# Inverse norms of layer 0 computed from rows loaded a second time and passed through DRAM

**Trace summary.** The page is one execution under the profiler, slowest core; times in us unless marked ns, Lnnn a source line. Parts: engine busy times, 40 slices in busy tenths (PEclk is TensorE's granted clock), DMA queues, the critical chain, the costliest instruction groups (busy, mean ns, idle before and its releaser), DMA issues.

```text
span 934.4 us, 15972 instructions; the slowest of 8 cores (931.3 to 934.4 us)
## 1 busy us (share of the span) xinstructions
PE 913.8 (98%) x4552; PEld 432.2 (46%) x4642; DVE 582.9 (62%) x988; ACT 407.0 (44%) x922; POOL 411.8 (44%) x380
## 2 busy tenths in 40 slices
PE   7989999999999999999999999999999999999997
PEld 4544444444444444444444444444444444444443
DVE  3566787958858686786845455464554644655436
ACT  4253555555564545534345343334324243243323
POOL 5343436453553544435544453443534425434341
PEclk9999999999999999999999999999999999999999
DMA  9998343946566252446979635233333334231142
GB/s 187 179 206 234 114 113 113 135 86 196 108 148 165 91 136 91 124 108 135 205 169 201 159 113 124 71 133 113 114 112 123 104 91 142 85 135 46 56 149 113
DMA packets 65526, 122.12 MB, mean 131 GB/s; under 512 B 13456, under 2 KB 42640, under 8 KB 65440
## 3 DMA queue, kind: packets, MB, share of 16 engines
q1 hardware_dynamic: 59968, 104.08, 39.6%
q0 software_dynamic: 5328, 16.91, 11.6%
q10 hardware_dynamic: 144, 0.10, 0.0%
HBM read 104.39 MB, written 33.57 MB: 148 GB/s over the span
## 4 chain that ended last, share of the span: by engine, by line
PE 89%; DMA 4%; issue 2%; DVE 2%; ACT 1%; POOL 1%; DVEq 0%; SPq 0%; ACTq 0%; POOLq 0%
PE psG L508 53%; PE psO L674 21%; PE psG L624 12%; DMA Win<-win 3%; DMA ring<-x 2%; PE psG L637 2%; PE psG L655 1%; DVE tmpw L914 1%; PE psO L655 1%; ACT xs L727 1%; POOL small L1073 0%; ACT xs L701 0%; DVE hT L848 0%; ACT xs L734 0%; DVE hT L868 0%
## 5 line engine op out<-in xcount | busy, mean ns | idle before, releaser
L508 PE MATMUL psG<-hT,Win 128*128 128x512 bf16 (+1 forms) x2534 | 565.5, 376 | 4.1 <-DVE hT L868 0.4
L508 PEld LDWEIGHTS psG<-hT,Win 128*128 128x128 bf16 x2592 | 250.5, 98 | 284.7 <-issue 5.0
L1134 POOL TENSOR_TENSOR ring<-ring,tmpo 128x1024 f32<-128x1024 f32 x59 | 143.8, 2438 | 80.6 <-DVE tmpo L1029 78.5
L814 ACT ACTIVATE tmpo<-psO 128x1024 f32<-128x1024 f32 x59 | 60.3, 1022 | 141.8 <-PE psO L674 141.8
L674 PE MATMUL psO<-Wout,yT 128*128 128x512 bf16 x503 | 115.1, 379 | 0.6
L624 PE MATMUL psG<-Wv,hT 128*128 128x512 bf16 x502 | 112.6, 379 | 0.7
L1116 POOL TENSOR_TENSOR small<-small 128x1 f32<-128x1 f32 x59 | 40.1, 680 | 158.1 <-DVE small L1022 158.1
L776 ACT ACTIVATE vbuf<-psG,small 128x512 bf16<-128x512 f32 x64 | 46.3, 773 | 127.1 <-DVE small L952 127.1
L1111 POOL TENSOR_TENSOR yT<-tmpa,tmps 128x512 bf16<-128x512 f32 x64 | 80.7, 1270 | 41.1 <-DVE tmps L958 40.7
L674 PE MATMUL psO<-Win,yT 128*128 128x512 bf16 x421 | 97.1, 379 | 0.6
L727 ACT ACTIVATE xs<-ring,small 128x256 bf16<-128x256 f32 x224 | 93.4, 498 | 3.5 <-POOL small L1073 3.5
(11 more groups left out here) (100 smaller groups left out, 778.9 us busy)
## 6 DMA issues: line engine op xcount, KB each, us to landing
ring<-x SPq DMA_DIRECT2D x72, 512.0 KB, 6.0
ring<-x SPq DMA_DIRECT2D x224, 128.0 KB, 3.8
x<-ring SPq DMA_DIRECT2D x32, 512.0 KB, 4.5
out<-ring SPq DMA_DIRECT2D x31, 512.0 KB, 2.8
Win<-win POOLq DMA_DIRECT2D x8, 512.0 KB, 13.1
Win<-winz POOLq DMA_DIRECT2D x8, 512.0 KB, 14.6
Wout<-wout POOLq DMA_DIRECT2D x4, 512.0 KB, 25.1
Wv<-winv POOLq DMA_DIRECT2D x4, 512.0 KB, 14.0
```

The lines of the kernel that those rows point to most:

```text
L508: i = e.matmul(out=dst, lhsT=Win[:, slot, dk, :], rhs=rhs[:, dk, :], start=(dk == 0), stop=(dk == 7))
L814: e.activation(out=tmpo[nOut[s] % 2][:, :], in_=pso(k, j), func=AF.Square, scale=RD, accum_out=c_pss(k, j)).then_inc(a_po, 1)
L1134: e.tensor_tensor(out=x_in[:, :], in0=x_in[:, :], in1=tmpo[n % 2][:, :], op=ALU.add).then_inc(g_add, 1)
```

**Starting point.**

- time, median of 3 runs: 936.22 us (935.31 to 939.56)
- the profiled execution: 935.92 us
- its span, slowest core: 934.4 us (cores 931.3 to 934.4)
- TensorE busy: 913.8 us, 98%
- VectorE, ScalarE, GpSimd busy: 582.9, 407.0, 411.8 us (62%, 44%, 44%)
- DMA: 122.12 MB, mean 131 GB/s
- a permuted piece of a row, issue to landing: 3.8 us
- a whole row, issue to landing: 6.0 us
- chain that ended last: TensorE 89%, DMA 4%

**Task.**

```python
def rmsnorm(x, g):
    xf = x.astype(jnp.float32)
    y = xf * lax.rsqrt(jnp.mean(xf * xf, axis=-1, keepdims=True) + EPS)
    return (y * g.astype(jnp.float32)).astype(x.dtype)

def even_layer(h, w_in, conv_w, pool_w, pool_scale, w_out):
    proj = h @ w_in
    xa, gb, gc, za, xp, zp = jnp.split(
        proj, np.cumsum([A_WIDTH] * 4 + [B_WIDTH]).tolist(), axis=-1)
    ya = short_gated_conv(xa, gb, gc, conv_w) * jax.nn.silu(za)
    yb = multiscale_pool(xp, pool_w, pool_scale) * jax.nn.silu(zp)
    return jnp.concatenate([ya, yb], axis=-1) @ w_out

def reference(...):
    for i in range(DEPTH):
        h = rmsnorm(x, pre_norm[i])
        ...                      # m = even_layer or odd_layer of h
        x = x + rmsnorm(m, post_norm[i])
    return x
```

**Modification.** For tiles 3 to 7 the four squares with accumulation over the permuted pieces, the ssum product on TensorE, VectorE's epsilon and GpSimd's power of 8 columns go. In their place ScalarE loads each row block of 128 tokens a second time, unpermuted, into half of vbuf (ldn; two buffers, the next load issued behind the square of the one before), squares it in place with one accumulation (sqx), GpSimd adds epsilon and takes the power for the tile's four columns (rx), SyncE stores them to DRAM (xst), and ScalarE issues four loads that bring them back permuted (xld) in the following tile, ahead of the scaling. Tile 2 keeps the old way. The squares of layer 0's results (sqn) go to a buffer of their own. For the last row block, epsilon is added once the second of three sums is there, and the products of the second and third piece with the gain come behind the sum of the norm.

```diff
             st += head
-            st += [("A", k, 0)] + nxt(("sq", 0), ("sq", 1))
+            st += [("A", k, 0)] + ahead(("xld", 0), m=n) + square(0) + square(1)
             st += [("B", k, 0)] + prv(("out", 0)) + end + nxt(("ssum", 0), ("var", 0)) + prv(("pvar", 0)) + [("conv", k, 0)]
...
-            st += prv(("out", 1), ("pvar", 1)) + own(0) + done[0:1] + nxt(("sq", 2)) + prv(("pst", 1)) + mid2 + done[1:]
+            st += prv(("out", 1), ("pvar", 1)) + own(0) + done[0:1] + square(2) + prv(("pst", 1)) + mid2 + done[1:]
...
-            st += [("B", k, 1)] + nxt(("sq", 3), ("tr", 0))
+            st += [("B", k, 1)] + square(3) + nxt(("tr", 0))
...
-            st += prv(("pst", 2)) + mid3 + nxt(("pre", 2), ("pre", 3)) + [("B", k, 2)]
+            st += ahead(("rx", 0)) + prv(("pst", 2)) + mid3 + ahead(("xst", 0)) + nxt(("pre", 2), ("pre", 3)) + [("B", k, 2)]
...
+        def ahead(*kinds, m=k + 2):
+            return [(kind, m, i) for kind, i in kinds if NPE < m < NT]
+
+        def square(u, m=k + 2):
+            more = ("ldn", m, u + 2) if u < 2 else ("ldn", m + 1, u - 2)
+            return ([("sqx", m, u)] + [more] * (more[1] < NT)) if NPE < m < NT else []
...
+    xn_d = dt("xn", [NT, 128, 4], F32, kind="Internal").ap()
...
+        junk = sb("junk", [128, D], BF16)
...
+        nat = lambda u: vbuf[:, 2 * (u % 2):2 * (u % 2) + 2, :].rearrange("p t e -> p (t e)").bitcast(F32)
...
+                if kind == "xst":
+                    e.wait_ge(g_xr, nRx["rx", k, 0])
+                    e.dma_start(out=xn_d[k, :, :], in_=c_xr(k)).then_inc(s_xst[par(k)], 16)
...
+                elif kind == "ldn":
+
+                    if nSqx["sqx", k, j] > 2:
+                        e.wait_ge(a_sqx, nSqx["sqx", k, j] - 2)
+                    else:
+                        e.wait_ge(p_tr, nTr["tr", -1, 0])
+                        e.wait_ge(s_ident, 1)
+                    e.dma_start(out=nat(j), in_=x_d[k * T + j * 128:k * T + j * 128 + 128, :]).then_inc(s_nat[j % 2], 16)
+                elif kind == "xld":
+                    e.wait_ge(s_xst[par(k)], 16 * nXn(k))
+                    e.wait_ge(a_xs, nPre["pre", k - 2, 3])
+                    if k - 2 < NPE:
+                        e.wait_ge(g_xs, 4)
+                    for a in range(4):
+                        e.dma_start(out=c_r(k, 0, 16)[32 * a:32 * a + 32, :].rearrange("j (g u) -> j g u", g=4),
+                                    in_=xn_d[k, :, :].rearrange("(g j) u -> j g u", j=32)
+                                    ).then_inc(s_xld[par(k)], 16)
+                elif kind == "sqx":
+
+                    e.wait_ge(s_nat[j % 2], 16 * ((k - NPE - 1) * 2 + j // 2 + 1))
+                    if k >= NPE + 3:
+                        e.wait_ge(g_xr, nRx["rx", k - 2, 0])
+                    e.activation(out=nat(j), in_=nat(j), func=AF.Square, scale=RD,
+                                 accum_out=c_xss(k, j)).then_inc(a_sqx, 1)
                 elif kind == "sqn":
 
                     e.wait_ge(g_add, nOut["out", k, j])
-                    if nSqn[s] > 4:
-                        e.wait_ge(a_sqn, nSqn[s] - 4)
+                    if nSqn[s] > 1:
+                        e.wait_ge(a_sqn, nSqn[s] - 1)
...
-                    if k < NT:
+                    if k <= NPE:
                         e.wait_ge(g_r, nVar[var_of(k, j)])
                     else:
                         e.wait_ge(*loaded("ldp", k, j))
-                        e.wait_ge(s_rld[par(k)], 64 * ((k - NT) // 2 + 1))
+                        if k < NT:
+                            e.wait_ge(s_xld[par(k)], 64 * nXn(k))
+                        else:
+                            e.wait_ge(s_rld[par(k)], 64 * ((k - NT) // 2 + 1))
...
-                    for i, (lo, hi) in enumerate(pieces(f)[:-1]):
-                        e.wait_ge(a_fin, nFin(f, i))
-                        e.tensor_tensor(out=tmp[:, lo:hi], in0=ps_piece(k, j, i), in1=gpo[:, l, lo:hi],
-                                        op=ALU.mult).then_inc(d_fmul, 1)
+                    lo, hi = pieces(f)[0]
+                    e.wait_ge(a_fin, nFin(f, 0))
+                    e.tensor_tensor(out=tmp[:, lo:hi], in0=ps_piece(k, j, 0), in1=gpo[:, l, lo:hi],
+                                    op=ALU.mult).then_inc(d_fmul, 1)
+                    e.wait_ge(a_fin, nFin(f, last - 1))
                     e.tensor_scalar(out=c_ft(k, j), in0=c_fs(k, j, 0), scalar1=c_fs(k, j, 1) if last == 2 else 0.0,
                                     scalar2=EPS, op0=ALU.add, op1=ALU.add).then_inc(d_fsum, 1)
                     e.wait_ge(a_fin, nFin(f, last))
                     e.wait_ge(d_fsum, f + 1)
                     e.tensor_scalar(out=c_pv(k, j), in0=c_fs(k, j, last), scalar1=c_ft(k, j), scalar2=None,
                                     op0=ALU.add).then_inc(d_fv, 1)
-                    lo, hi = pieces(f)[last]
-                    e.tensor_tensor(out=tmp[:, lo:hi], in0=ps_piece(k, j, last), in1=gpo[:, l, lo:hi],
-                                    op=ALU.mult).then_inc(d_fmul, 1)
+                    for i in range(1, last + 1):
+                        lo, hi = pieces(f)[i]
+                        e.tensor_tensor(out=tmp[:, lo:hi], in0=ps_piece(k, j, i), in1=gpo[:, l, lo:hi],
+                                        op=ALU.mult).then_inc(d_fmul, 1)
...
+                elif kind == "rx":
+                    xss = small[:, 370 + par(k) * 8:374 + par(k) * 8]
+                    e.wait_ge(a_sqx, nSqx["sqx", k, 3])
+                    e.tensor_scalar(out=xss, in0=xss, scalar1=EPS, scalar2=0.0, op0=ALU.add,
+                                    op1=ALU.add).then_inc(g_xeps, 1)
+                    e.wait_ge(g_xeps, nRx[s])
+                    if k >= NPE + 3:
+                        e.wait_ge(s_xst[par(k)], 16 * (nXn(k) - 1))
+                    e.tensor_tensor(out=c_xr(k), in0=xss, in1=neghalf(4), op=ALU.pow).then_inc(g_xr, 1)
```

More of the change, by code:

```diff
@@ L63, in nxt @@
             return [] if last else [(kind, n, i) for kind, i in kinds
-                                    if n < NT or kind not in ("sq", "ssum", "var")]
+                                    if n <= NPE or kind not in ("sq", "ssum", "var")]
+        def ahead(*kinds, m=k + 2):
[3 more added lines that the diff above has]
+            return ([("sqx", m, u)] + [more] * (more[1] < NT)) if NPE < m < NT else []
         def own(u, q=p):
@@ L109, in _order @@
             st += [("A", k, 0), ("B", k, 0), ("out", p, 0), ("pvar", p, 0), ("conv", k, 0), ("pst", p, 0)] + mid1
-            st += [("A", k, 1)] + nxt(("sq", 0), ("sq", 1)) + [("conv", k, 1), ("out", p, 1), ("pvar", p, 1)] + own(0)
+            st += [("A", k, 1)] + nxt(("sq", 0), ("sq", 1)) + ahead(("ldn", 0), ("ldn", 1)) + [("conv", k, 1), ("out", p, 1), ("pvar", p, 1)] + own(0) + square(0)
             st += [("pst", p, 1)] + mid2 + [("B", k, 1)] + nxt(("ssum", 0), ("var", 0), ("sq", 2))
-            st += [("A", k, 2)] + nxt(("sq", 3), ("pre", 0), ("pre", 1)) + [("out", p, 2), ("pvar", p, 2)] + own(1) + [("conv", k, 2)]
+            st += [("A", k, 2)] + nxt(("sq", 3), ("pre", 0), ("pre", 1)) + square(1) + [("out", p, 2), ("pvar", p, 2)] + own(1) + square(2) + [("conv", k, 2)]
             st += [("pst", p, 2)] + mid3 + nxt(("tr", 0)) + [("B", k, 2)] + nxt(("ssum", 1), ("var", 1), ("tr", 1))
             st += [("A", k, 3)] + nxt(("pre", 2), ("pre", 3), ("tr", 2), ("tr", 3), ("gm", 0))
-            st += [("out", p, 3), ("pvar", p, 3), ("conv", k, 3)] + own(2) + [("pst", p, 3), ("B", k, 3)]
+            st += square(3) + [("out", p, 3), ("pvar", p, 3), ("conv", k, 3)] + ahead(("rx", 0)) + own(2) + [("pst", p, 3), ("B", k, 3)] + ahead(("xst", 0))
         elif layer_of(k) == 0:
             st += head
-            st += [("A", k, 0)] + nxt(("sq", 0), ("sq", 1))
+            st += [("A", k, 0)] + ahead(("xld", 0), m=n) + square(0) + square(1)
             st += [("B", k, 0)] + prv(("out", 0)) + end + nxt(("ssum", 0), ("var", 0)) + prv(("pvar", 0)) + [("conv", k, 0)]
@@ L251, in build_nc @@
         identb = sb("identb", [128, 128], BF16)
-        small = sb("small", [128, 370], F32)
+        junk = sb("junk", [128, D], BF16)
+        small = sb("small", [128, 386], F32)
         psG = [ps(f"psG{i}", [128, 2 * 512], F32) for i in range(3)]
@@ L269, in build_nc @@
         s_rst, s_rld = [[sem(f"{n}{i}") for i in range(2)] for n in ("norms_stored", "norms_in")]
+        s_nat, s_xst, s_xld = [[sem(f"{n}{i}") for i in range(2)] for n in ("rows_in", "row_norms_stored", "row_norms_in")]
+        a_sqx, g_xeps, g_xr = [sem(n) for n in ("act_x_sq", "pool_x_eps", "pool_x_r")]
         a_sqn, g_neps, g_rn = [sem(n) for n in ("act_row_sq", "pool_row_eps", "pool_row_r")]
@@ L318, in build_nc @@
         c_nss = lambda k, u: small[:, 354 + par(k) * 8 + u:355 + par(k) * 8 + u]
-        sq_to = lambda k, u: vbuf[:, u, :] if (k, u) < (NT - 2, 3) else xpbuf[u][:, 0:512].bitcast(BF16)
```

(28 more changed lines are left out.)

**After the run.** The kernel now needs 1.8% more time.

| | before | after |
|---|---|---|
| time, median of 6 runs | 935.84 us | 952.94 us |
| ratio | | 1.0181 (95%: 1.0164 to 1.0198) |
| spans of the cores, profiled execution | 931.3 to 934.4 us | 935.1 to 953.1 us |
| TensorE's idle time before its groups, 75 to 880 us, over 0.45 us each | none on any core | 4.9 to 17.8 us, by core |
| start of the first layer-1 V matmul, core 4 | 456.5 us | 476.7 us |

The kernel became slower by 1.8%. One execution of the six of each kernel was in a slower state (1064.88 and 1124.89 us; in the latter one die was granted 0.82 to 0.84 of the full clock), and the ratio leaves it out. The whole delay is there when layer 1 begins (20.2 us on core 4, 19.8 us at its end). The time is the slowest core's, and the cores, within 3.1 us of each other before, now lie 18 us apart; which core is the slowest differs from one execution to the next.

A forecast was written before the change was run, and what follows sets the result against it. The prediction took TensorE to bound the kernel where the change acts. From 936.2 us it took 2.0 us for ten block products and 0.3 us at the end, giving 933.9; it predicted 934.0 us, range 931.5 to 937.0.

The forecast's parts named there:

- TensorE bounds; only what leaves its stream or makes it wait moves the end: From 180 us on, projection matmuls had 1.0 us idle before them in 300 us; ScalarE, GpSimd and VectorE have slack.
- The ten block products give back 1.5 to 2.8 us, I take 2.0: TensorE, tiles 3 to 7, two products each: roughly 0.15 us apiece, at most 0.28; 2.0 us taken as gain.
- ScalarE does less: ScalarE's squares for a row: four of 405 ns become one of 1047 ns, 0.57 us less.
- A row is asked for two squares ahead, so I count no wait: Second row loads, 20 x 0.5 MB, and four small loads a tile: a row lands in 4 to 6 us; no wait.
- Epsilon ahead gives 0.3 us at the end: Last row's norm: the sum starts at about 929.0 instead of 929.32 us, 0.3 us gained; two products hide beside GpSimd's power.
- The strongest way to slower is ScalarE held up by the round trip, 941 us: Late row or norm reload delays ScalarE's evictions, then TensorE: 1 to 1.5 us in five tiles, about 941 us; slower 0.07.

**Why the prediction was wrong.**

The prediction was 934.0 us, by its sum a gain of 2.3 us, in a range of 931.5 to 937.0 with a chance of 0.07 for slower by over 0.5%. Measured were 952.94 us, ratio 1.0181 (95%: 1.0164 to 1.0198).

**The main cause.** The change put a round trip through DRAM under ScalarE's in-order stream: ScalarE waits for the store of the norms to land before it goes on to evictions that TensorE needs. The store of tile 4's norms was issued when all eight cores wrote layer 1's row sums to DRAM as 1024 single elements of 4 bytes each, and it took 18.0 to 21.2 us to land on the four cores that issued last (9.4 to 12.6 us on the others). TensorE then waited 4.7 to 12.2 us ahead of an output product near 208 us and found half the clock behind the wait. On the slowest core ScalarE stood 7.7 us at the landing and 6.7 us in issuing the reload, 5.39 us of these in one issue, whose cause stays open. With the row sums stored in rows of 32 bytes and nothing else changed, the store landed in 7.7 to 11.5 us, that wait was gone on all cores, and the kernel was 1.007 times the kernel before on its chip, where three variants that kept the elements took 1.015 to 1.017 times its time. With the other two waits removed as well, the kernel took 935.33 us, ratio 0.9996 (0.9986 to 1.0006), so the three waits are the whole loss. The forecast gain did not come even then: on the slowest core of the profiled execution a norm store that landed in 10.9 us led to a wait of 2.7 us. In the kernel before, storing the row sums in rows changed nothing (0.9998, 0.9988 to 1.0007): the slow elements hurt only where an engine with work for TensorE waits behind them.

**"TensorE bounds; only what leaves its stream or makes it wait moves the end": right.** On the slowest core the waits summed to 17.8 us and the half clock behind them cost 4.7 us; less 1.4 us of products gone that is 21.1 us, and layer 1 began 20.2 us later than before; the 0.9 us between them are not accounted for.

**"The ten block products give back 1.5 to 2.8 us, I take 2.0": the size was off.** Start to start of the matmuls around one is 3.59 us with it and 3.45 without: 0.14 us each, 1.4 us in all. The prediction had read 0.15 us off its own rows and then went up towards the modelled duration of 0.28 us, which overlaps the next matmul.

**"ScalarE does less": right in the sum and beside the point.** Its busy time fell from 407.0 to 397.8 us (slowest core of each kernel). But tile 1 does both, the old squares of tile 2 and the new ones of tile 3, and two of these (1.06 us each, 0.6 us of idle time behind one for its sum, in front of the next load and eviction) came ahead of work that tile 2's norms waited for. TensorE began tile 2 with a wait of 2.4 to 3.2 us on each core. With the four squares moved behind tile 2's scaling, in a run that also delayed the reload and the row-sum store, that wait was gone on all eight cores.

**"A row is asked for two squares ahead, so I count no wait": this is the step that failed.** It priced the loads of the rows, which indeed cost little, and for the norms gave no landing at all. The chain is store, wait for its landing, reload, scaling. The page before showed 3.8 and 6.0 us for pieces and rows. Stores of norms of the same shape, 128 pieces of 16 bytes, were in the trace before; its view of the DMA issues has their median on the slowest core, and that of the small reloads, in the last column (us to landing):

```profile
small<-rn SPq DMA_DIRECT2D x32, 2.0 KB, 2.6
...
rn<-small SPq DMA_DIRECT2D x8, 2.0 KB, 8.4
```

The store of the first tile took 6.1 to 15.7 us (7 of 8 cores recorded). Already the norm store of tile 3, the quick one at 2.2 to 3.1 us, held ScalarE up by 5.4 us on the slowest core, its wait and the issue of the reload taken together: it was issued at 131.1 us, when ScalarE already stood at the wait. TensorE then waited 1.1 to 3.2 us at 148 us.

**"Epsilon ahead gives 0.3 us at the end": the size was off.** From ScalarE's last read to the last scaling it is 1.41 us instead of 1.57, 0.16 us on each core. The prediction let the sum start as the read ended. It starts 0.36 us after the read's beginning, 0.17 us behind its end, where before it was 0.57 us, so it came 0.21 us earlier, and the scaling behind it 0.16 to 0.17 us.

**"The strongest way to slower is ScalarE held up by the round trip, 941 us": the right mechanism, at a third of its price and a chance of 0.07.** It was priced as 1 to 1.5 us in each of five tiles, 5 to 7.5 us in all; on the slowest core the two waits that it caused (3.2 and 12.2 us) and the lower clock behind them took 20.1 us. It struck at one or two tiles on each core, with 1.1 to 3.2 us for tile 3, up to 12.2 us for tile 4 on the four late cores, and 1.2 and 2.4 us for tile 5 on two of the others; and what sets the time is the slowest of eight cores, while the fastest lost only 3.8 us.

**When the landing is told.** On the slowest core the 128 packets of tile 4's norm store (16 bytes, 0.03 us each in the median) had all begun by 193.5 us, behind 4096-byte packets of 1 to 2 us, and the landing was told at 200.0 us. By the Trainium skill, "DMA: Bandwidth & Descriptors", section "Queues, rings and completion order", the semaphore increment of a DMA lands only after every earlier write from that DMA engine, across its queues. The trace fits this and does not show it: the recorded packets of the row store ahead had ended by 193.4 us, 6.6 us before the landing. By the Trainium skill, the same page, section "Issuing engines are not separate DMA queues", the DMAs of all engines run on the same 16 DMA engines, so that another issuing queue buys no path of its own; no run here tried another queue for the norms. By the Trainium skill, the same page, section "Specifications", transfers under 512 bytes are done by read-modify-write. Both the 4-byte and the 32-byte store lie under that. Yet norm stores of 17 us and more came only with the first, which has eight times the packets (7.2 to 13.4 us with the second, over two runs), and no run separates their number from their size.

**What stays open.** That the element-wise stores of the other cores slow a core's writes rests on three things: the order of the cores; the slowest core, where the row store was slow before its own elements began; and one core whose norm store took 19.8 us with its own row-sum store held back. No run changed the stores of some cores alone, and which part of the path to DRAM they share was not isolated. Each of the three waits was removed, but the first two never by themselves.

**What to carry to other kernels.**

A value that goes out to DRAM and back costs the landing of its store at that moment, not a typical one: look in the trace for stores of the same shape near the same time, on every core, and see what else is queued ahead of them. Put the wait for it where the engine has nothing behind it that the bounding engine needs, with room for the slowest landing on the slowest core. A slow small store is harmless until something on the path waits behind it, so a change that adds such a wait should first look for the worst writer near it.

**What the hardware showed that was not expected.**

- While eight cores each stored 1024 elements of 4 bytes, 4096-byte packets of a row store on one core took 1.05 to 2.07 us on average (stretches of 3 us) instead of 0.16 us for an earlier row store, and that core's DMA moved 18 to 29 GB/s at a busy share of 0.73 to 0.97. The elements' own packets began in a few microseconds, but the stores landed in 16.5 to 27.2 us; as 128 rows of 32 bytes they landed in 7.3 to 11.2 us in one run and 7.0 to 13.1 us in another.
- A reload of 16-byte pieces issued behind two 512 KB rows on ScalarE's queue took 9.1 to 18.1 us to land for tile 4, against 4.1 to 12.0 us (seven cores recorded) where it was issued ahead of them. For tile 3 it took 3.6 to 6.0 us behind the rows and 3.8 to 8.1 us ahead of them, so it was not the place in the queue alone.
- The issue of a reload of 2 KB by ScalarE, 0.45 us as a rule, took 5.39 us once on the slowest core, at 200.5 us, while a 16384-byte packet of the instruction queue was under way (199.66 to 205.53 us). Over the changed kernel and its five variants eight issues of ScalarE longer than 1.5 us ended 0.2 to 0.6 us behind a slow packet of that queue, while others, the longest (8.3 us) among them, had none beside them; so a late load of instructions is likely for the 5.39 us and not shown. Together with the 7.7 us at the wait it led to the 12.2 us. On the three other late cores the four issues took 1.8 us together and TensorE waited 4.7 to 6.5 us.
- A wait of TensorE cost more than its length on some cores and not on others: 3.2 us of idle time were followed by 2.9 us lost at the 1.2 GHz level, 12.2 us by 1.8 us, and on another core 2.45 us by 1.3 us (48 matmuls took 11.94 us from start to start instead of 10.69). On four other cores waits of 2.7 to 3.2 us left the clock at 2.4 GHz.
